# adaLN columns by pairs of feature tiles, with four projection tiles accumulated between their slots

## The chip, the cores and the metric

The kernel runs as one launch on the 8 cores of one Trainium2 chip. Its time is the device time in microseconds of the slowest core. All eight cores run the same program: each computes what all tokens share by itself, and its own 64 of the 512 latent tokens to the end.

## What is computed

One layer of a diffusion trunk over 512 latent tokens and 256 context tokens of 2048 features. What matters here is its first part:

```python
sh1, sc1, g1, sh2, sc2, g2 = ada_mod(c[:, None, :], ada_w[l], ada_b[l])        # silu(c) @ ada_w + ada_b, split in 6
sh1c, sc1c, g1c, sh2c, sc2c, g2c = ada_mod(c_ctx[None, :], ada_w[l], ada_b[l])
hn_lat = rmsnorm(h, norm1_g[l]) * (1.0 + sc1) + sh1
hn_ctx = rmsnorm(hc, norm1_g[l]) * (1.0 + sc1c) + sh1c
pc = jnp.split(hn_ctx @ w_in, IN_OFFSETS, axis=-1)
pl = jnp.split(hn_lat @ w_in, IN_OFFSETS, axis=-1)
```

After it come latent attention, a bidirectional mLSTM, neighbourhood attention, the output matrix, a ConvFFN and the final RMSNorm. Inputs and output are float32.

## The kernel before

Weights come as one stream of slots, 128 x 1024 floats (512 KB) each, on SyncE's DMA queue (L426), into a ring of five places (`RING`). SyncE waits for the place to be free before it issues a slot, and everything behind waits with it. In the stream stand first 64 adaLN slots (`ADA_U` = 8 units of `UQ` = 8 slots; a unit is 512 of the 4096 columns of the first shift and scale), then the 86 slots of the projections, then the output matrix and the FFN. Ahead of the stream the same queue loads the condition and the four pieces of x, transposed (L394, L397).

Head. ScalarE squares the 16 feature tiles of x, TensorE sums them (L492, L493), ScalarE takes the root, VectorE the reciprocal (L1199) and multiplies x by it (L1201). TensorE multiplies each adaLN slot by the two conditions in float32 (L521), two k to a slot, in two banks by turns. After the eight slots of a unit ScalarE copies the rows (L899, `rows_to_turn`), and TensorE turns them to columns (`ada_columns`, L508) after the next unit. A slot is free when TensorE has used it. The shifts of all tiles come first, in units 0 to 3, and the scales in units 4 to 7. VectorE waits for all eight (`col_done`), then adds the bias (L1205) and forms the scale (L1206).

Scaling. Each of the 16 tiles of x gets scale and shift: even tiles on VectorE (L1210), odd ones on GpSimd (L445), the context columns on ScalarE (L900, `scale_context`). For matmuls in the faster float32 format each operand is split into a high and a low half, and three products are summed (high x high, high x low, low x high). ScalarE copies the high half of x (L899), VectorE subtracts for the low half (L1226). At the end two operations zero the halo columns of the halves that lie outside the sequence (L1230, L1231).

Projections. The order is written out by `projection_slots`: 13 shared tiles of 128 output features over all tokens (two slots each: the latent keys 0 and 1, the rope key with the gates, six mLSTM keys, four neighbourhood keys), five own units of 512 features over the core's own 68 tokens (eight slots each), five value units (four slots each). One own slot stands behind each shared or value slot, from the second tile on. A slot goes through three places: ScalarE makes its high half (`high_of`), VectorE its low half (`low_of`, L1215), TensorE uses them (L578, L579 shared, L589 own, L612 value); with the low half its place in the ring is free. There are three places for halves (`SPLIT_B`). Between the low halves VectorE multiplies the remaining 64 adaLN bands, 1 MB each, by the condition row and sums them (`ada`, L1238), from a ring of two that GpSimd's queue fills (L449); it does one per slot, but not for the first slot of an own unit and not where it does the taps of an mLSTM key (`key_taps`, L1248). All these are in one queue of VectorE.

Of the kernel before, what the change touches and what calls it, by code (L numbers as in the profile page):

```python
# [13 lines left out]
P = 128  # L14
# [39 lines left out]
WIN = 512  # L54
# [9 lines left out]
S_MK, S_NK = N_KV + 1, N_KV + 1 + N_MK  # L64
# [17 lines left out]
def projection_slots():  # L82

    slots, own = [], 0
    for kind, units, parts in (("shared", SHARED, SH_Q), ("value", N_VAL, VA_Q)):
        for a in range(units):
            for j in range(parts):
                slots.append((kind, a, j, j == parts - 1))  # L90
                if (kind, a) != ("shared", 0) and own < OWN_U * UQ:
                    u, q = divmod(own, UQ)
                    slots.append(("own", u, q, q == UQ - 1))
                    own += 1
    return slots
# [11 lines left out]
T_PROJ = ADA_U * UQ  # L107
# [54 lines left out]
put_in("normed_high", ("squares", 2, COLS), ("rstd", COLS))  # L162
# [42 lines left out]
def build_program(shapes):  # L205
# [88 lines left out]
    x_rooted, hi_hn, pad_ok = sem("x_rooted"), sem("normed_high_done"), sem("padding_zeroed")  # L294
# [15 lines left out]
    mod_ok, ctx_scaled, odd_scaled = sem("scale_done"), sem("context_scaled"), sem("odd_tiles_scaled")  # L310
# [58 lines left out]

    def turn_bank(u):  # L370

        return 4 + u if u < OWN_EARLY else 3
# [4 lines left out]
                  for s in range(a, z)]  # L377

# [11 lines left out]
    with es, nc.Block() as block:  # L390

        @block.sync
        def _(sp):
            sp.dma_start(cond_in[:, :, :], A["cc"]).then_inc(cc_ld, 16)  # L394
            xT = A["xT"].rearrange("(k p) t -> p k t", p=P)
            for n in range(4):
                sp.dma_start(x[:, 4 * n:4 * n + 4, :], xT[:, 4 * n:4 * n + 4, :]).then_inc(x_ld[n], 16)  # L397
            for n in range(TILES):

                old = n - (RING if n < T_OUT else LATE)  # L400
                if n < T_OUT:
                    if old >= T_PROJ:
                        sp.wait_ge(pl_ok, old - T_PROJ + 1)
                    elif old >= 0:
                        sp.wait_ge(tile_done, old + 1)
# [4 lines left out]
                elif n == T_OUT:  # L410

                    sp.wait_ge(pl_ok, len(PROJ))
# [22 lines left out]
        def _(pool):  # L435
            pool.dma_start(cond[:, :], A["cond"].broadcast_to([P, DM])).then_inc(rows_ld, 16)
            for name, t in CONSTS:
                pool.dma_start(whole(t), A[name]).then_inc(cst_ld, 16)
            for t in range(ADA2):
                if t == 2:  # L440

                    pool.wait_ge(mod_ok, 1)
                    pool.wait_ge(x_rooted, KT)
                    for k in range(1, KT, 2):
# [32 lines left out]
        def _(pe):  # L477
# [33 lines left out]
            for c in range(ADA_U):  # L511
                if c >= 2:
                    pe.wait_ge(row_cp, c - 1)
# [1111 lines left out]
```

## Time and profile before

| | us |
|---|---|
| median of 3 runs | 1273.17 (1273.09 to 1274.32) |
| span of the profiled execution, slowest core (core 5) | 1278.2 |
| spans of the eight cores in it | 1255.9 to 1278.2 |
| TensorE busy | 1119.5 (88%) |
| VectorE busy | 685.0 (54%) |
| ScalarE busy | 477.5 (37%) |
| GpSimd busy | 68.9 (5%) |
| DMA read from HBM | 323.69 MB |

The profile is one execution, recorded on the slowest core; its span is the only time that it gives, and it is 5.0 us above the median of the runs. The page cuts the span into 40 slices of 32 us. Shares of busy time are means over stages that are limited by different things, so the table by stage, the chain of waits and the rows of single engines are what is read. A matmul's record is longer than the pace at which matmuls follow each other: the pace is the difference of two starts.

### The profile page before, as it was taken

What the parts mean: (1) busy time and instruction counts of PE and PEld (TensorE: products, weight loads), DVE (VectorE), ACT (ScalarE), POOL (GpSimd) and SP (SyncE); (2) the same over time, 40 slices, a digit from 0 to 9 for tenths busy, and PEclk for the clock granted to TensorE, in tenths of its full rate; (3) what the DMA queues carried; (4) which work ended last, traced back from release to release, by engine and by line L of the source; (5) the groups of instructions that cost most, each with busy time, mean ns of one, the idle gap of its engine ahead of it and who ended that gap; (6) DMA issues with size and microseconds to landing.
All of it is one profiled execution on the core that took longest, in us unless ns stands there. A gap on an engine that the chain in (4) does not pass through costs nothing.

```text
span 1278.2 us, 16760 instructions; the slowest of 8 cores (1255.9 to 1278.2 us)
## 1 busy us (share of the span) xinstructions
PE 1119.5 (88%) x5902; PEld 742.1 (58%) x5902; DVE 685.0 (54%) x871; ACT 477.5 (37%) x630; POOL 68.9 (5%) x107
## 2 busy tenths in 40 slices
PE   4777599999998998989999899897999999998775
PEld 1211178788887897989964555564555555553211
DVE  0320196657655655552325424687999899871000
ACT  2300262232331221222222113575888888860000
POOL 3000140000000000000010000000000000000000
PEclk9999899999999999999996999898999999999998
DMA  9799928888898998983059113599999999999995
GB/s 272 265 320 319 301 74 293 282 268 275 275 301 274 294 294 284 291 278 122 8 181 309 26 30 136 163 339 327 333 331 329 336 330 329 329 336 330 326 333 187
DMA packets 85170, 333.19 MB, mean 261 GB/s; under 512 B 9400, under 2 KB 13340, under 8 KB 76702
## 3 DMA queue, kind: packets, MB, share of 16 engines
q1 hardware_dynamic: 66768, 241.25, 57.0%
q0 software_dynamic: 12800, 83.00, 21.0%
q10 hardware_dynamic: 5520, 7.87, 1.7%
q8 instruction: 49, 0.80, 0.2%
q14 instruction: 33, 0.27, 0.1%
HBM read 323.69 MB, written 8.39 MB: 260 GB/s over the span
## 4 chain that ended last, share of the span: by engine, by line
PE 49%; DMA 25%; DVE 8%; issue 8%; SPq 6%; ACT 3%; DVEq 0%; ACTq 0%; POOL 0%; POOLq 0%
PE ps L837 16%; DMA ada_ring<-in_ada_rest 13%; PE ps L578 7%; DMA weight_ring<-in_stream 6%; SPq L426 6%; PE ps L612 5%; PE ps L579 4%; PE ps L485 3%; DMA normed<-in_xT 3%; DVE ffn_work L1434 3%; DVE weight_low L1397 2%; PE ps L589 2%; ACT ffn_work L900 2%; PE ps L521 2%; PE ps L486 1%
## 5 line engine op out<-in xcount | busy, mean ns | idle before, releaser
L1238 DVE SCALAR_TENSOR_TENSOR ada_ring<-ada_ring,cond_rows 128x2048 f32<-128x2048 f32 x64 | 146.6, 2291 | 119.9 <-DMA ada_ring<-in_ada_rest 119.9
L899 ACT ACTIVATE projection_high<-weight_ring 128x1024 fp32r<-128x1024 f32 x86 | 90.3, 1058 | 186.9 <-PE ps L612 96.8
L837 PE MATMUL ps<-weight_high,ffn_in_high 128*66 128x512 f32 x352 | 140.4, 399 | 21.5 <-DVE weight_low L1397 14.9
L612 PE MATMUL ps<-projection_high,normed_high 128*128 128x256 f32 x480 | 137.6, 287 | 12.0 <-DVE projection_low L1215 12.0
L837 PE MATMUL ps<-weight_low,ffn_in_high 128*66 128x512 f32 x352 | 139.2, 395 | 0.0
L837 PE MATMUL ps<-weight_high,ffn_in_low 128*66 128x512 f32 x352 | 138.9, 395 | 0.0
L612 PE MATMUL ps<-projection_high,normed_low 128*128 128x256 f32 x480 | 136.8, 285 | 0.0
L612 PE MATMUL ps<-projection_low,normed_high 128*128 128x256 f32 x480 | 136.8, 285 | 0.0
L1215 DVE TENSOR_TENSOR projection_low<-weight_ring,projection_high 128x1024 fp32r<-128x1024 f32 x86 | 104.5, 1221 | 32.8 <-ACT projection_high L899 32.8
L1397 DVE TENSOR_TENSOR weight_low<-late_ring,weight_high 128x1024 fp32r<-128x1024 f32 x86 | 101.9, 1221 | 7.1 <-ACT weight_high L899 6.0
L612 PEld LDWEIGHTS ps<-projection_high,normed_high 128*128 128x128 f32 x480 | 92.6, 193 | 15.5 <-issue 14.6
L578 PE MATMUL ps<-normed_high,projection_high 128*128 128x512 f32 x208 | 84.1, 405 | 14.9 <-DVE normed_low L1226 8.1
L899 ACT ACTIVATE weight_high<-late_ring 128x1024 fp32r<-128x1024 f32 x86 | 89.4, 1062 | 17.1 <-PE ps L837 16.8
L521 PE MATMUL ps<-weight_ring,cond_silu 128*32 128x512 f32 x256 | 66.2, 644 | 31.7 <-DMA weight_ring<-in_stream 31.6
L612 PEld LDWEIGHTS ps<-projection_low,normed_high 128*128 128x128 f32 x480 | 92.6, 193 | 0.4
L612 PEld LDWEIGHTS ps<-projection_high,normed_low 128*128 128x128 f32 x480 | 92.7, 193 | 0.0
L899 ACT ACTIVATE rows_to_turn<-ps 66x512 f32<-66x512 f32 (+2 forms) x43 | 25.1, 584 | 179.1 <-PE ps L521 96.7
L837 PEld LDWEIGHTS ps<-weight_high,ffn_in_high 128*66 128x66 f32 x352 | 48.3, 137 | 60.6 <-issue 31.5
L578 PE MATMUL ps<-normed_low,projection_high 128*128 128x512 f32 x208 | 83.3, 400 | 0.0
L578 PE MATMUL ps<-normed_high,projection_low 128*128 128x512 f32 x208 | 83.0, 399 | 0.0
L837 PEld LDWEIGHTS ps<-weight_high,ffn_in_low 128*66 128x66 f32 x352 | 48.3, 137 | 33.7 <-issue 0.6
L837 PEld LDWEIGHTS ps<-weight_low,ffn_in_high 128*66 128x66 f32 x352 | 48.4, 138 | 29.5 <-issue 0.5
(272 smaller groups left out, 1875.0 us busy)
## 6 DMA issues: line engine op xcount, KB each, us to landing
weight_ring<-in_stream SPq DMA_DIRECT2D x220, 512.0 KB, 8.8
ada_ring<-in_ada_rest POOLq DMA_DIRECT2D x64, 1024.0 KB, 9.0
late_ring<-in_stream SPq DMA_DIRECT2D x122, 512.0 KB, 16.4
spare_ring<-in_stream SPq DMA_DIRECT2D x39, 512.0 KB, 15.4
probs_ring<-in_stream SPq DMA_DIRECT2D x39, 512.0 KB, 16.6
hidden_ring<-in_stream SPq DMA_DIRECT2D x26, 512.0 KB, 15.1
normed<-in_xT SPq DMA_DIRECT2D x4, 1672.0 KB, 28.7
keys<-key_stage ACTq DMA_DIRECT2D x10, 384.0 KB, 6.5
```

Source lines behind the costliest of these rows:

```text
L426: sp.dma_start(slot(n), A["stream"][n]).then_inc(loaded(n)[0], 16)
L485: mm(ps[0:parts, b, :], lhs, rhs[:, 0:SEQ], start=start, stop=stop)
L521: ins = mm(ps[32 * g:32 * g + 32, 4 + c % 2, :], cs[:, k, :], slot_rows(n)[:, kk, :], start=(k < 4), stop=(k >= KT - 4), skip_group_check= ...
L578: mm(ps[:, b, :], wt[:, kk, :], xt[:, k, 0:SEQ], **flags)
L579: ins = mm(ps[:, b + 1, 0:CTX], wt[:, kk, :], xt[:, k, C_CTX:COLS], **flags)
L612: ins = mm(ps[:, b + i // 2, (i % 2) * VW:(i % 2 + 1) * VW], xt[:, k, c0:c0 + P], wt[:, kk, :], start=(k == 0 and n == 0 and i % 2 == 0), ...
L837: ins = mm(ps[0:EXT, u % 2, :], t[:, k, :], w[:, kk, :], start=(k == 0 and i == 0), stop=(k == KT - 1 and i == 2))
L899: return nc.scalar.activation(to, frm, func, scale=scale, **more)
L1215: tt(p_lo[:, q % SPLIT_B, :], slot(T_PROJ + q), p_hi[:, q % SPLIT_B, :].bitcast(F32), ALU.subtract).then_inc(pl_ok, 1)
L1238: stt(ada_ring[:, t % 2, :], ada_ring[:, t % 2, :], 1.0, cond[:, :], ALU.mult, ALU.mult, accum_out=ada_sums[:, t:t + 1]).then_inc(ada_ok, 1)
L1397: tt(w_lo[:, n % SPLIT_D, :], slot(T_OUT + n), w_hi[:, n % SPLIT_D, :].bitcast(F32), ALU.subtract).then_inc(lo_ok, 1)
L1434: ins = stt(y[:, v % 4, m, :], ps[:, 2 + (OUT_U + v) % 2, m * EXT + w:m * EXT + w + OWN], ffc[:, c, w:w + 1], y[:, v % 4, m, :], ALU.mult, ...
```

## The change

The columns of the first shift and scale are ordered anew on the host: unit c now has the shifts of the two feature tiles 2c and 2c+1 and their scales. As soon as the columns of a unit are there, VectorE forms shift and scale of these two tiles and multiplies x by scale and rstd in one operation a piece (latent with own, and context); ScalarE writes the high half with the shift as bias; VectorE adds the shift and subtracts the high half for the low half; the halo mask follows by pairs. The separate multiplication by rstd and GpSimd's scaling are gone.

A ninth slot stands behind the eight adaLN slots of each unit (`HEAD_Q`): the rows of w_in for the unit's two feature tiles, 512 columns wide, that is the first four shared tiles (latent keys 0 and 1, rope key and gates, neighbourhood key 0). TensorE accumulates these four tiles over the eight units (`first_tile`), one tile behind each of the slots q = 4 to 7 of the following unit, and the last unit's four after its columns. They take six banks (ps 0 to 5), so the adaLN rows have one bank (6) and the columns bank 7. The first `shared` slots leave the list, and 78 remain; the mLSTM keys now come last of the shared tiles; and ahead of each of the first eight wide slots stand two own slots.

Further: TensorE waits for all constants before its first matmul, and does the sums of squares in fours between the slots of unit 0; the pieces of x are issued ahead of slots 2, 4, 6 and 8; the condition row and the remaining adaLN bands are loaded only after units 5 and 6 have their scales, and the silu of that row comes after the copies of the first four tiles.

```diff
+                for _ in range(2 if wide < UQ else 1):
+                    if own < OWN_U * UQ:
+                        u, q = divmod(own, UQ)
+                        slots.append(("own", u, q, q == UQ - 1))
+                        own += 1
                 slots.append((kind, a, j, j == parts - 1))
-                if (kind, a) != ("shared", 0) and own < OWN_U * UQ:
-                    ...
+                wide += 1
...
+HEAD_Q = UQ + 1
+T_PROJ = ADA_U * HEAD_Q
...
@@ sync
             for n in range(TILES):
+                if n in (2, 4, 6, 8):
+                    i = n // 2 - 1
+                    sp.dma_start(x[:, 4 * i:4 * i + 4, :], xT[:, 4 * i:4 * i + 4, :]).then_inc(x_ld[i], 16)
                 old = n - (RING if n < T_OUT else LATE)
                 if n < T_OUT:
                     if old >= T_PROJ:
-                        sp.wait_ge(pl_ok, old - T_PROJ + 1)
+                        sp.wait_ge(pl_ok, FIRST_U + old - T_PROJ + 1)
                     elif old >= 0:
-                        sp.wait_ge(tile_done, old + 1)
+                        u, q = divmod(old, HEAD_Q)
+                        if q < UQ:
+                            sp.wait_ge(tile_done, ada_slots(u, q))
+                        else:
+                            sp.wait_ge(pl_ok, u + 1)
...
@@ tensor
+            def first_tile(v, t):
+                pe.wait_ge(pl_ok, v + 1)
+                w_hi_v, w_lo_v = (s[:, v % SPLIT_B, :].rearrange(...)[:, :, t * P:(t + 1) * P] for s in (p_hi, p_lo))
+                for kk in range(FIRST_K):
+                    k = FIRST_K * v + kk
+                    pe.wait_ge(hn_ok, k + 1)
+                    for i, (wt, xt) in enumerate(((w_hi_v, x_hi), (w_hi_v, x_lo), (w_lo_v, x_hi))):
+                        mm(ps[:, t, :], wt[:, kk, :], xt[:, k, 0:SEQ], start=first, stop=last)
+                        ins = mm(ps[:, 4 + t // 2, half], wt[:, kk, :], xt[:, k, C_CTX:COLS], ...)
+                if t == FIRST_T - 1:
+                    ins.then_inc(p_used, 1)
             for c in range(ADA_U):
+                if c >= 1:
+                    pe.wait_ge(row_cp, c)
                 for q in range(UQ):
+                    ada_rows(c, q)
+                    if c == 0 and q % 2 == 1:
+                        sums_of_squares(4 * (q // 2), 4 * (q // 2) + 4)
+                    if c >= 1 and q == 0:
+                        ada_columns(c - 1)
+                    if c == 1 and q == 0:
+                        pe.wait_ge(root_ok, 2)
+                    if c >= 1 and q >= UQ - FIRST_T:
+                        first_tile(c - 1, q - (UQ - FIRST_T))
             ada_columns(ADA_U - 1)
+            for t in range(FIRST_T):
+                first_tile(ADA_U - 1, t)
...
                     if a == 0 and j == 0:
-                        pe.wait_ge(sh_read, SHARED - N_MK)
+                        pe.wait_ge(mk_taps, N_MK)
...
@@ scalar
+                go(rows_sb[:, c % 2, :], ps[:, 6, :], ACT.Copy).then_inc(row_cp, 1)
+                high_of(c)
+                for k in range(FIRST_K * c, FIRST_K * (c + 1)):
+                    act.wait_ge(scaled, k + 1)
+                    s = shift_at(k)
+                    go(x_hi[:, k, 0:C_CTX], x[:, k, 0:C_CTX], ACT.Identity, mod1[:, s, 0:1])
+                    go(x_hi[:, k, C_CTX:COLS], x[:, k, C_CTX:COLS], ACT.Identity, mod1[:, s, 1:2]).then_inc(hi_hn, 1)
...
@@ vector
+            for c in range(ADA_U):
+                ...
+                dve.wait_ge(col_done, c + 1)
+                dve_done(dve, tt(mod1[:, unit_c, :], ps[:, 7, ...], each(ada_b[:, unit_c], 2), ALU.add))
+                stt(scl1[:, two, :], mod1[:, scales, :], 1.0, each(g1col[:, two], 2), ALU.add, ALU.mult).then_inc(mod_ok, 1)
+                dve.wait_ge(mod_ok, c + 1)
+                for k in ks:
+                    for i, side in enumerate(sides):
+                        ins = stt(x[:, k, side], x[:, k, side], scl1[:, k, i:i + 1], rstd[:, side], ALU.mult, ALU.mult)
+                    ins.then_inc(scaled, 1)
+                for k in ks:
+                    dve.wait_ge(hi_hn, k + 1)
+                    s = shift_at(k)
+                    for i, side in enumerate(sides):
+                        ins = stt(x_lo[:, k, side], x[:, k, side], mod1[:, s, i:i + 1], x_hi[:, k, side].bitcast(F32), ALU.add, ALU.subtract)
+                    ins.then_inc(hn_ok, 1)
+                low_of(c)
+                dve.wait_ge(hn_ok, FIRST_K * (c + 1))
+                tt(x_hi[:, two, at_own], ...)
+                tt(x_lo[:, two, at_own], ...).then_inc(own_ok, 1)
```

## Rows read from the trace of the kernel before

**Rows 1.** The page, 40 slices: busy tenths of TensorE and of the DMA engines.
```profile
PE   4777599999998998989999899897999999998775
DMA  9799928888898998983059113599999999999995
```
**Rows 2.** Busy time by stage: sum and mean by engine, granted clock, DMA share, GB/s.
```profile
52.00:154.30 102.30, 70.86 (x300) 18.09 (x300) 20.12 (x17) 5.73 (x9) 0.00 (x0) 0.95 0.99 314
154.30:182.90 28.60, 20.51 (x96) 16.53 (x97) 27.27 (x31) 23.87 (x35) 16.41 (x8) 0.82 0.30 98
182.90:644.30 461.40, 442.68 (x2878) 390.99 (x2876) 264.91 (x247) 118.63 (x133) 34.98 (x66) 0.99 0.77 248
```
**Rows 3.** Timeline of ScalarE, 57 to 153 us: first and last of eight row copies.
```profile
57.84 0.60 ACT L899 ACTIVATE rows_to_turn<-ps 128x512 f32<-128x512 f32 x1 [6.33 <-PE ps L521]
...
152.44 0.60 ACT L899 ACTIVATE rows_to_turn<-ps 128x512 f32<-128x512 f32 x1 [13.10 <-PE ps L521]
```
**Rows 4.** Timeline of TensorE: start, time, operation, idle before it and who ended it.
```profile
72.16 1.05 PE L508 MATMUL ps<-pick_condition,rows_to_turn 128*128 128x2 f32 x8
73.14 1.05 PE L521 MATMUL ps<-weight_ring,cond_silu 128*32 128x512 f32 x4
...
160.12 0.77 PE L578 MATMUL ps<-normed_high,projection_high 128*128 128x512 f32 x1 [5.91 <-DVE normed_low L1226]
...
162.17 0.63 PE L578 MATMUL ps<-normed_high,projection_high 128*128 128x512 f32 x1
...
165.99 0.40 PE L578 MATMUL ps<-normed_low,projection_high 128*128 128x512 f32 x1
...
167.04 0.39 PE L578 MATMUL ps<-normed_low,projection_high 128*128 128x512 f32 x1
```
**Rows 5.** Chain that ended last, 347 to 560 us: first and last of sixteen transfers.
```profile
349.60 9.71 DMA ada_ring<-in_ada_rest
...
526.34 12.65 DMA ada_ring<-in_ada_rest
```
**Rows 6.** Waits, 154.3 to 644.3 us: total, times, longest.
```profile
PE ps L612 <- DVE projection_low L1215: 12.0, 6, 2.7
...
PE ps L578 <- DVE projection_low L1215: 6.7, 5, 2.0
```
**Rows 7.** Timeline of GpSimd: issue of the last small load.
```profile
10.19 0.57 POOL L438 DMA_DIRECT2D valid<-in_valid  x1
```
**Rows 8.** DMA issues, 0 to 20 us: size, us from issue to landing.
```profile
valid<-in_valid POOLq DMA_DIRECT2D x1, 34.0 KB, 13.0
```
**Rows 9.** Chain that ended last, 45 to 60 us: start, time, what.
```profile
44.76 0.86 PE ps L492 x2
...
46.16 0.86 PE ps L492 x2
...
50.05 3.29 DMA weight_ring<-in_stream
```
**Rows 10.** Timeline of VectorE, 0 to 230 us.
```profile
57.10 15.12 DVE L1201 TENSOR_TENSOR normed<-normed,rstd 128x836 f32<-128x836 f32 x16
...
154.95 0.58 DVE L1210 TENSOR_SCALAR normed<-normed,scale_first,mod_first 128x580 f32<-128x580 f32 x1
```
**Rows 11.** Groups by line, 154.3 to 644.3 us: busy us, mean ns of one, idle before.
```profile
L1215 DVE TENSOR_TENSOR projection_low<-weight_ring,projection_high 128x1024 fp32r<-128x1024 f32 x86 | 104.5, 1221 | 32.8 <-ACT projection_high L899 32.8
...
L1226 DVE TENSOR_TENSOR normed_low<-normed,normed_high 128x836 fp32r<-128x836 f32 x16 | 17.0, 1100 | 1.0 <-ACT normed_high L899 1.0
...
L1248 DVE SCALAR_TENSOR_TENSOR key_stage<-ps,ml_conv,key_stage 128x511 f32<-128x511 f32 (+1 forms) x24 | 14.2, 614 | 24.2 <-ACT key_stage L900 22.9
L899 ACT ACTIVATE normed_high<-normed 128x836 fp32r<-128x836 f32 x16 | 14.1, 889 | 1.3 <-DVE normed L1210 1.3
...
L900 ACT ACTIVATE normed<-normed,mod_first,scale_first 128x256 f32<-128x256 f32 x16 | 9.3, 590 | 0.0
```
**Rows 12.** Busy time in 160 to 165 us; the third number from the end is the granted clock.
```profile
160.00:165.00 5.00, 4.88 (x15) 4.24 (x16) 5.00 (x6) 5.00 (x9) 5.00 (x3) 0.50 0.02 7
```

More of the change, by code:

```diff
@@ L82, in projection_slots @@
 def projection_slots():
-    slots, own = [], 0
-    for kind, units, parts in (("shared", SHARED, SH_Q), ("value", N_VAL, VA_Q)):
-        for a in range(units):
+    slots, own, wide = [], 0, 0
+    for kind, first, units, parts in (("shared", FIRST_T, SHARED, SH_Q), ("value", 0, N_VAL, VA_Q)):
+        for a in range(first, units):
             for j in range(parts):
+                for _ in range(2 if wide < UQ else 1):
[3 more added lines that the diff above has]
+                        own += 1
                 slots.append((kind, a, j, j == parts - 1))
-                if (kind, a) != ("shared", 0) and own < OWN_U * UQ:
-                    u, q = divmod(own, UQ)
-                    slots.append(("own", u, q, q == UQ - 1))
-                    own += 1
+                wide += 1
     return slots
@@ L368, in build_program, with shift_at @@
     OUTER = (0, 2)
+    def shift_at(k):
+        return WT * (k // FIRST_K) + k % FIRST_K
     def turn_bank(u):
@@ L498, in _, with sums_of_squares @@
             pe.wait_ge(cst_ld, 16 * len(CONSTS))
+            def sums_of_squares(a, z):
+                for k in range(a, z):
+                    pe.wait_ge(sq_ok, k + 1)
+                    mm(ps[:, 0, :], ones[:, :], sq[:, k % 2, 0:512], start=(k == 0), stop=(k == KT - 1))
+                    mm(ps[:, 1, 0:COLS - 512], ones[:, :], sq[:, k % 2, 512:COLS], start=(k == 0), stop=(k == KT - 1)
+                       ).then_inc(sq_used, 1)
             def slot_rows(n):
@@ new lines, in first_tile @@
+            def first_tile(v, t):
+                pe.wait_ge(pl_ok, v + 1)
+                w_hi_v, w_lo_v = (s[:, v % SPLIT_B, :].rearrange("p (k c) -> p k c", c=WIN)[:, :, t * P:(t + 1) * P] for s in (p_hi, p_lo))
+                for kk in range(FIRST_K):
+                    k = FIRST_K * v + kk
+                    pe.wait_ge(hn_ok, k + 1)
+                    for i, (wt, xt) in enumerate(((w_hi_v, x_hi), (w_hi_v, x_lo), (w_lo_v, x_hi))):
+                        first, last = (k == 0 and i == 0), (k == KT - 1 and i == 2)
+                        mm(ps[:, t, :], wt[:, kk, :], xt[:, k, 0:SEQ], start=first, stop=last)
+                        half = slice(t % 2 * CTX, (t % 2 + 1) * CTX)
+                        ins = mm(ps[:, 4 + t // 2, half], wt[:, kk, :], xt[:, k, C_CTX:COLS], start=(first and t % 2 == 0), stop=last,
+                                 skip_group_check=True)
+                if t == FIRST_T - 1:
+                    ins.then_inc(p_used, 1)
@@ L967, in _ @@
                     own_by_features(a - 1)
+                if kind == "value" and a == 0 and j == 0:
+                    key_silu(N_MK - 1)
                 if kind == "value" and a == N_VAL - 1 and j == 0:
@@ L1233, in ada @@
+            for q in range(SPLIT_B):
+                low_of(FIRST_U + q)
             def ada(t):
@@ L1260, in _ @@
                 kind, a, j, last = PROJ[q - LAG]
-                if kind == "shared" and last and S_MK <= a < S_NK:
+                if kind == "shared" and last and a >= S_MK:
                     key_taps(a - S_MK)
```

224 lines of the change are left out of this document (107 added, 117 removed).

## The prediction

> **What bounds the kernel now.** I read the page first: TensorE's digits are 4 to 7 in the first five of 40 slices, and there the DMA digits are at 7 to 9 [rows 1]. The table by stage then separates three regimes [rows 2]. From 52.0 to 154.3 us the first 64 weight slots of adaLN stream in: DMA share 0.99, 314 GB/s, VectorE and ScalarE almost idle. From 154.3 to 182.9 the DMA share is 0.30 and VectorE is busy 27.27 of 28.60 us: scale, shift and split of 16 feature tiles, in which TensorE does one shared tile, two slots. From 182.9 to 644.3 the other 84 projection slots run, TensorE mostly full. From 644.3 on nothing in the diff touches the order of the work.
>
> The rows of ScalarE's row copies tell the pace of the first stage: eight copies from 57.84 to 152.44, so 94.6/7 = 13.5 us a unit of eight slots, or 1.7 us a slot [rows 3]. TensorE needs about 1.0 us of each: the columns of a unit start at 72.16, the next slot at 73.14, and the same holds for a slot beside other work, 0.98 to 1.05 us [rows 4]. So there is a gap of 0.7 us a slot, some 5.5 us a unit, in which the change wants to put 8.4 us of projection. So not all of it can be free.
>
> The chain of waits shows a second bound, in the projections: from 349.6 on it goes through the ring of two buffers for the other adaLN rows. Sixteen of its transfers start between 349.60 and 526.34; each cycle is landing, VectorE's multiplication and a new issue, (526.34 - 349.60)/15 = 11.8 us for two transfers, 5.9 us each [rows 5]. TensorE hides nearly all of it, because before it needs such a transfer only every 5 to 6 us: over both stages it waits 12.0 + 6.7 us for the low halves that stand behind those transfers in VectorE's queue [rows 6].
>
> **Prices.** A slot of a shared tile is eight k of six matmuls: in the rows at full clock one k takes 167.04 - 165.99 = 1.05 us [rows 4], so 8.4 us. A value slot has the same number of moving columns, 8.4. An own slot has two k with 512 moving columns where a shared k has 768: 2 x 1.05 x 512/768 = 1.40. The 84 slots after 182.9 are 44 wide and 40 own: 44 x 8.4 + 40 x 1.4 = 425.6 us of the 461.4; 17 of the rest are waits on low halves [rows 6], 19 are transposes, the latents, the gates and spells of low clock.
>
> **The change, part by part.**
>
> 1. Head of the kernel. TensorE now waits for all constants before its first matmul. The last small load is issued at 10.2 us and takes 13.0; without the row of conditions ahead of it 0.7 us earlier, and with less beside it, so 20 to 23, taken 21 [rows 7, 8]. Then it does eight slots (8 x 1.0) and sixteen sums of squares (1.4 each, 44.76 to 46.16 in the chain) [rows 9]: 21 + 8 + 22.5 = 51.5. Before, the last three begin at 44.76, so they end at 49.0, and root and reciprocal take until 57.1 [rows 10], 8.0 us; so 59.5 after. The x pieces that now stand behind slots 2 to 8 on SP's queue come in time for this: 11 MB at 314 GB/s is 35 us. The columns of unit 0 are ready by then, so VectorE starts unit 0 at 59.5.
>
> 2. The chain of one unit. This decides. The ring has five slots and a unit has nine, the ninth being the projection slot, which is freed only when its low half is taken. Slot q = 4 of unit c+1 lies in the place of the ninth slot of unit c. So SP's queue stands, with all later loads behind it, until the low half of unit c is done; that is the last step of VectorE's chain on the columns of unit c; those come only after slot q = 0 of unit c+1. From the end of the columns:
>  - mod and scale 0.7 (columns' end at 154.3 to the first scale at 154.95) [rows 10].
>  - Scale of two tiles. Before, 836 columns of two tensors take 1.10, and a scalar_tensor_tensor of 511 is 0.61 [rows 11], so 836 about 1.0 by columns. Two pieces (580 + 256) I take at 1.1 a tile: first 1.8, second 2.9.
>  - ScalarE's high half with bias, two pieces: before 0.59 for 256 and 0.89 for a plain copy of 836 [rows 11]; 580 with a bias 0.8. So 1.35 a tile: 3.25 and 4.6.
>  - Low half: the first at 4.4, the second from 4.7 to 5.8, then the low half of the slot, 1.22 [rows 11]: 7.0. SP issues at 7.1.
>  - Landing on a queue that had gone idle: issued 50.05, 3.29 us [rows 9], and 0.1 to TensorE: 3.4. So slot 4 is there at 10.5.
>  - TensorE: slots 1 to 3 fill the first 3 us, then it idles 7.5. From 10.5: slot 4 (1.05), first tile 2.1, three times slot and tile (3.1), slot 0 of the next unit 1.0, columns 1.0. That is 10.5 + 1.05 + 2.1 + 9.3 + 2.0 = 24.95 us. The three loads behind slot 4 land at 1.7 each, ahead of TensorE's 3.1, so transfers don't bind further.
>  - Clock. After the 5.91 us without a matmul before 160.12 the granted clock is 0.50 from 160 to 165, the lower of its two levels [rows 4, 12]; the first k there takes 162.17 - 160.12 = 2.05 us, twice the 1.05 at 165.99 [rows 4]. Five us at half speed cost 2.4 us. I take this in each unit (none is the other end): P = 27.3.
>
>  The Trainium skill (TensorE: Matmul & The Clock Gate, "HAM oscillation — how this bites in real kernels") tells of a kernel that alternates short bursts of matmuls with waits for a transfer and starts each burst on the slow clock. The trace agrees in kind, by the spell above. By that rule the clock falls in every unit; without it the sum is the second rival's.
>
>  Unit 7 has no next slot 0, then the wait of 7.1 us for its own halves, four tiles 8.4 and the clock 2.4: -1.0 + 7.1 + 8.4 + 2.4 = 16.9. End of the four tiles: 59.5 + 7 x 27.3 + 16.9 = 267.5.
>
> 3. What that replaces: 182.9, with one tile done. Three more tiles are six wide slots, 50.4, so the point that answers to it before is 233.3. The head loses 34.
>
> 4. Taken away: sixteen multiplications by rstd (57.10 on), which lay under the slots' transfers [rows 10], worth nothing; GpSimd's eight scalings and ScalarE's context scalings, which were part of the 28.6 us already counted in point 3. The masks now come in pairs behind the low half of a slot, about 0.4 us, under TensorE's tiles.
>
> 5. Projections: 78 slots, 38 wide and 40 own: 319 + 56 = 375 of work, and the 19 as before. Order: two own slots now come ahead of each of the first eight wide ones. These 24 slots are 8 x (2.8 + 8.4) = 90 us for TensorE, but VectorE wants 21 adaLN transfers in them. At 5.9 each, less about 8 for two that lie ready, that is 116: 26 us of waits, mostly as low halves that come late. The next 48 slots are 24 x 9.8 = 235 us for 40 transfers, 236: even, so I take 4 us for jitter; the bounds are 0 and the 17 of before. Value unit 0 now waits for the taps of the last ML key tile (ScalarE 1.0, four taps at 0.61 [rows 11], less an own slot of 1.4 that covers): 3, at most 9 if VectorE stands in a transfer. Waits 26 + 4 + 3 = 33. ScalarE has four tiles' copies and the silu of the condition row ahead of its next high half: at 0.89 for 836 columns [rows 11] that is 3.6 and 2.2, with a table load about 8 us; the three slots already split cover 11.2. The last adaLN transfer now belongs to the slot four from the end; behind it 33.6 us of slots hide the small tables and the squares. Both cost nothing.
>  Sum: 375 + 19 + 33 = 427. End of projections 267.5 + 427 = 694.5, before 644.3: +50.
>
> The profiled execution has a span of 1278.2 us, 5.0 above the median of the runs, 1273.2. So the span would be 1328 and the time 1273.2 + 50 = 1323.
>
> **Rivals.**
>  - Clock stays up (chance 0.2). For it: the short gaps of the first stage leave it high, PE digits of 7 with long waits between [rows 1]; against it: the 5.9 us gap [rows 4, 12]. It gives back 8 x 2.4 = 19 us: 1304.
>  - The other side, faster (0.1): the free place in the ring comes in time. If the halves of unit c are done while slots 0 to 3 of the next unit run, a unit costs what TensorE does in it, 8 x 1.0 + 1.0 + 8.4 = 17.4 us, and the head ends at 59.5 + 121.8 + 14.5 = 196. Then -22: 1251. It decides at the chain of 7.1 + 3.4 us against three slots, 3 us: the chain would have to shrink to less than a third, or the slot would have to be freed elsewhere. The idle engines of the first stage speak for it, the in-order queue of SP against it. In this case the change does what its words say, projections between slots at the pace of the stream.
>  - The ring of two transfers slows further (0.1), as the stream's own demand rises by half in the first 24 slots. The first critical transfer takes 9.71 us and the last 12.65 [rows 5]; a cycle of 13 us, 6.5 each, gives 64 x 6.5 - 8 + 37 = 445 for the projections, +18: 1341.
>  - That the change doesn't do what it says is in part the forecast: tiles are accumulated between slots, but not in the gaps that the transfers left, as the transfers stop for them.
>
> **How the numbers follow.** Forecast 0.6, clock 0.2, faster 0.1, slower ring 0.1. The time is the likeliest case, 1323. Its own bounds: a slot at 0.7 instead of 1.0 beside matmuls gives 7 x 2 back and waits of 17 instead of 33 give 16, down to 1293 together with some of the clock; a chain one us longer (7), landing at 4.4 (7), 9 for the taps (6) and a slower ring bring 1350. Range 1288 to 1350; the faster rival is left out. What this kernel's measurement can tell from no change is about 0.2%: faster 0.1, same 0.02, slower 0.88.
>
> **What would show it.** Right: in the profile after, ScalarE's row copies 25 to 28 us apart; one gap of 7 to 8 us a unit on TensorE, released by a transfer of the ring; SP's queue waiting for VectorE's low half; DMA share near 0.55 where it was 0.99; granted clock at half behind each gap; first own slot near 267; waits for the low half some 30 us among the first 24 slots. Wrong: copies 17 us apart (faster rival), a clock at 1.00 throughout (second), or low halves on time there. If VectorE's chain is much shorter than 7 us, step 2 fails first.

## The result, and the profile after

| | before | after |
|---|---|---|
| median, us | 1273.74 (1273.09 to 1275.07) | 1341.63 (1339.33 to 1342.94, 4 runs) |
| ratio | | 1.0519 (95%: 1.0497 to 1.0542) |
| span of the profiled execution, us | 1278.2 | 1337.7 |
| spans of the eight cores in it | 1255.9 to 1278.2 | 1323.5 to 1337.7 |

The change makes the kernel 68 us slower; the prediction was 1323, 50 us slower. The two spans differ by 59.5. The other 8 us are where the two executions stand in the spread of the runs: before's span is 4.5 above the median of this table, after's profiled run, 1339.33, is 2.3 below its own and 1.6 above its span. In some executions of any kernel the cores of one die have a lower granted clock than those of the other and take some per cent longer; the times below leave such executions out, but for one range that is called one of five executions, and in the last experiment, where cores 4 to 7 are so throughout, spans and stages are those of cores 0 to 3.

The page of the changed kernel, 40 slices of 33 us; the answer to [rows 1], with the granted clock:

```profile
PE   4556777487879998999999899897999999999775
...
PEclk9877888789889998999999699988999999999999
DMA  9455445548886887998715812289999999999995
```

The stream that kept the first five slices at digits 7 to 9 [rows 1] is at 4 and 5 through eight slices, and the granted clock, 7 to 8 tenths there, is below full speed.

The table by stage, the answer to [rows 2]. The columns are those of [rows 2]; the rows from 147.00 to 171.00 are one unit of the head, cut fine:

```profile
59.50:147.00 87.50, 56.73 (x255) 31.19 (x252) 19.59 (x38) 11.55 (x18) 0.00 (x0) 0.77 0.52 162
147.00:155.00 8.00, 2.10 (x15) 0.56 (x14) 6.58 (x13) 2.31 (x4) 0.00 (x0) 0.97 0.00 0
155.00:159.00 4.00, 0.40 (x2) 0.22 (x4) 0.00 (x0) 0.00 (x0) 0.00 (x0) 0.50 0.84 253
159.00:163.00 4.00, 4.00 (x12) 2.16 (x9) 0.00 (x0) 0.00 (x0) 0.00 (x0) 0.50 1.02 416
163.00:167.00 4.00, 4.00 (x17) 2.46 (x16) 0.00 (x0) 0.00 (x0) 0.00 (x0) 0.78 0.38 136
...
279.20:400.00 120.80, 98.41 (x474) 76.28 (x473) 72.36 (x64) 34.87 (x40) 10.57 (x20) 0.92 0.79 275
400.00:507.00 107.00, 102.25 (x564) 84.96 (x563) 69.67 (x74) 32.97 (x36) 7.40 (x14) 1.00 0.78 273
507.00:640.50 133.50, 132.09 (x1022) 124.86 (x1022) 83.26 (x72) 32.78 (x38) 12.16 (x23) 0.98 0.87 291
640.50:706.90 66.40, 65.01 (x533) 62.96 (x532) 30.64 (x32) 13.73 (x19) 4.79 (x9) 1.00 0.39 139
706.90:1337.70 630.80, 553.91 (x2548) 300.38 (x2546) 371.82 (x574) 309.25 (x431) 7.08 (x10) 0.96 0.82 270
```

The page and these rows are of the slowest core, core 3. Eight us without one byte (DMA share 0.00) while VectorE works 6.58 of them; then 4 us in which the loads come and TensorE nearly stands; then 8 in which it works at a granted clock of 0.50 and, in part, 0.78. The four tiles end at 279.3 and the projections at 706.9, against 233.3 and 644.3. From there on 630.8 us are left, before 633.9: all of the loss lies in the head and the projections.

ScalarE's row copies, first, second and last of eight, the answer to [rows 3]:

```profile
53.41 0.60 ACT L953 ACTIVATE rows_to_turn<-ps 128x512 f32<-128x512 f32 x1
...
84.23 0.60 ACT L953 ACTIVATE rows_to_turn<-ps 128x512 f32<-128x512 f32 x1 [20.81 <-PE ps L541]
...
258.22 0.60 ACT L953 ACTIVATE rows_to_turn<-ps 128x512 f32<-128x512 f32 x1 [21.93 <-PE ps L541]
```

(258.22 - 84.23)/6 = 29.0 us a unit; 13.5 before. The other cores have 27.3 to 29.0. TensorE's timeline through one unit, the answer to [rows 4]:

```profile
146.21 1.05 PE L531 MATMUL ps<-pick_condition,rows_to_turn 128*128 128x2 f32 x8
147.19 1.91 PE L541 MATMUL ps<-weight_ring,cond_silu 128*32 128x512 f32 x12
158.60 1.92 PE L541 MATMUL ps<-weight_ring,cond_silu 128*32 128x512 f32 x4 [9.50 <-DMA weight_ring<-in_stream]
...
164.59 1.12 PE L541 MATMUL ps<-weight_ring,cond_silu 128*32 128x512 f32 x4
...
167.93 1.05 PE L541 MATMUL ps<-weight_ring,cond_silu 128*32 128x512 f32 x4
```

Columns (TensorE's turning of the rows), the three slots that are in the ring, and then 9.50 us of nothing, ended by a transfer. Slot 4 and its tile at the low clock take 164.59 - 158.60 = 5.99 us, the next pair 167.93 - 164.59 = 3.34.

What went on meanwhile stands on VectorE's timeline, and in the chain of waits (its last line):

```profile
147.37 0.17 DVE L1275 TENSOR_TENSOR mod_first<-ps,ada_bias 128x8 f32<-128x8 f32 x1 [21.36 <-PE ps L531]
...
147.91 2.35 DVE L1282 SCALAR_TENSOR_TENSOR normed<-normed,scale_first,rstd 128x580 f32<-128x580 f32 x4
150.50 2.35 DVE L1288 SCALAR_TENSOR_TENSOR normed_low<-normed,mod_first,normed_high 128x580 fp32r<-128x580 f32 x4 [0.24 <-ACT normed_high L954]
152.76 1.22 DVE L1266 TENSOR_TENSOR projection_low<-weight_ring,projection_high 128x1024 fp32r<-128x1024 f32 x1
```

```profile
154.06 4.41 DMA weight_ring<-in_stream
```

Shift and scale, the scaling and the low half of two tiles, and last the low half of the slot that holds the place; 153.98 minus the columns' end at 147.1 is 6.9 us. The load that SyncE then issues takes 4.41 us to land. That SyncE stood for this low half is in its own waits, 60 to 280 us; L432 is its wait for the place of a ninth slot:

```profile
SPq L432 <- DVE projection_low L1266: 94.9, 8, 21.6
```

The landing is not the same everywhere. In the six units from 84 us on it takes 5.13, 4.54, 4.41, 3.27, 3.45 and 5.68 us on core 3; on cores 1 and 7 it takes 3.2 to 3.4 in every unit, and a unit 27.4 and 27.5 us. From the chain of core 3, and then of core 1:

```profile
183.33 3.27 DMA weight_ring<-in_stream
...
238.81 5.68 DMA weight_ring<-in_stream
```

```profile
174.57 3.25 DMA weight_ring<-in_stream
...
229.15 3.42 DMA weight_ring<-in_stream
```

TensorE's waits up to 279 us, and from 279 to 400 (the first 24 slots of the projections):

```profile
PE ps L541 <- DMA weight_ring<-in_stream: 68.0, 7, 10.8
PE ps L541 <- DMA valid<-in_valid: 18.1, 1, 18.1
PE ps L554 <- DVE projection_low L1266: 7.0, 1, 7.0
...
PE ps L632 <- DVE projection_low L1266: 16.9, 6, 4.0
PE ps L643 <- DVE projection_low L1266: 5.5, 4, 2.1
```

Seven gaps, one in each unit after the first, are 68.0 us. That this is also what the kernel lost is chance: before, too, TensorE waited for the stream, 31.6 us in 44 pieces. In the projections the low halves are late by 22.4 us; before they were late by 18.7 in both stages together [rows 6].

### The profile page after: what moved, and what is told of

Same layout as the page of the kernel before. It is cut to its first block, busy times and chain, and to the rows that moved or that the text cites. A ratio compares the mean times of both kernels' runs of the same rounds, so it can differ in the third digit from the quotient of the medians.

```text
span 1337.7 us, 16886 instructions; the slowest of 8 cores (1323.5 to 1337.7 us)
## 1 busy us (share of the span) xinstructions
PE 1130.7 (85%) x5902; PEld 748.1 (56%) x5902; DVE 688.7 (51%) x923; ACT 474.1 (35%) x634; POOL 52.5 (4%) x99
## 4 chain that ended last, share of the span: by engine, by line
PE 57%; DMA 16%; DVE 11%; issue 7%; ACT 5%; SPq 2%; POOL 1%; ACTq 0%; DVEq 0%; POOLq 0%
PE ps L891 15%; PE ps L666 10%; DMA ada_ring<-in_ada_rest 8%; PE ps L554 4%; DMA late_ring<-in_stream 4%; PE ps L632 4%; PE ps L541 3%; PE ps L507 3%; DVE ffn_work L1500 3%; SPq L453 2%; DMA weight_ring<-in_stream 2%; PE ps L938 2%; PE ps L556 2%; DVE weight_low L1463 2%; PE ps L633 2%
## 5 line engine op out<-in xcount | busy, mean ns | idle before, releaser
L541 PE MATMUL ps<-weight_ring,cond_silu 128*32 128x512 f32 x256 | 63.4, 689 | 89.6 <-DMA weight_ring<-in_stream 68.0
L632 PE MATMUL ps<-normed_high,projection_high 128*128 128x512 f32 x144 | 59.3, 412 | 17.7 <-DVE projection_low L1266 17.7
L541 PEld LDWEIGHTS ps<-weight_ring,cond_silu 128*32 128x32 f32 x256 | 9.4, 115 | 110.6 <-issue 110.5
```

Source lines behind the costliest of these rows:

```text
L541: ins = mm(ps[32 * g:32 * g + 32, 6, :], cs[:, k, :], slot_rows(n)[:, kk, :], start=(k < 4), stop=(k >= KT - 4), skip_group_check=True)
L632: mm(ps[:, b, :], wt[:, kk, :], xt[:, k, 0:SEQ], **flags)
```

## The experiments

Each is an edit of the changed kernel unless it says otherwise. Times are medians, ratios are against the kernel before in the same series; its median there was 1273.9 us (for the order on VectorE, the 40 matmuls, the place of the tiles, and the own slots in the changed kernel), 1272.9 (for fewer bands) or 1270.9 (for the others but the last), so times of different series differ by up to 3 us from that alone. A stage is read from the profile of the slowest core, and, where it says so, as the median of the eight cores of that execution.

**The order on VectorE.** The theory: the ninth slot holds its place in the ring until the end of the chain on the columns. The low half of that slot needs no columns, so it can be done ahead of them.

```diff
+                low_of(c)
                 dve.wait_ge(col_done, c + 1)
...
-                low_of(c)
                 dve.wait_ge(hn_ok, FIRST_K * (c + 1))
```

> The changed kernel, with one step moved: VectorE takes the low half of unit c's ninth slot before it waits for the unit's columns, no longer after the halves of x. Nothing else differs. Ring theory: the 9.5 us gap of TensorE before slot q = 4 is the place in the ring that this low half frees. Freed early, slot 4 is there in time, the first tile waits only for the first half of x, 5.2 us behind the columns, and a unit costs 5.2 + 2.2 + 3 x 3.3 + 2.0 = 19.3 us where it is 29.2. Seven units give 69 us back: about 1272 us, the same as the kernel before. Rival, the chain from columns to halves: TensorE would wait for the halves of x anyway, and the low half of the slot is only the last 1.2 us of that chain; then a unit loses at most 1.2 us and the time is 1333 or more.

1281.4 us, ratio 1.0069 (1.0038 to 1.0101), 9 us above the expectation. One line moved gives back 60 of the 68 us: the place in the ring is the cause of the loss. The waits for the ring fall from 68.0 to 19.9 us, a unit takes 20.7 (row copies 79.12 to 203.09, six units), and the own slots start at 220.8. What remains of the gap:

```profile
149.66 1.92 PE L541 MATMUL ps<-weight_ring,cond_silu 128*32 128x512 f32 x4 [2.97 <-DMA weight_ring<-in_stream]
```

Still a transfer, and still the low clock behind it (1.92 us for the slot). The projections take 428.3 us, as in the changed kernel, though they begin 58 us earlier.

**The clock.** 40 short matmuls that touch no result stand behind slot q = 3 of each unit, and fill the gap.

```diff
+                    if c >= 1 and q == UQ - FIRST_T - 1:
+                        pe.wait_ge(mod_ok, c)
+                        for _ in range(40):
+                            mm(ps[:, 7, 256:384], ones[:, :], ones[:, :], start=True, stop=True, skip_group_check=True)
```

> The changed kernel, with 40 small float32 matmuls of ones (128 x 128, into an unused part of bank 7, after VectorE has read the columns) behind slot q = 3 of units 1 to 7, where TensorE stands idle; they last some 8.5 us and touch no result. Clock theory: slot 4 and the first tile run at the lower clock because of the gap before them, 1.92 + 4.1 us where they take 1.0 + 2.2 at full clock, 2.9 us a unit. Kept busy, they cost the full-clock time and the kernel 20 us less, about 1321, with the ring's wait unchanged. Rival: the lower clock comes from something else (the kind of work, the load of the chip) or the added matmuls delay slot 4: 1342 or more.

1326.8 to 1393 us in five executions, ratio 1.048 (1.031 to 1.065): so wide a spread decides nothing. So it went again, with 36:

> e2_warm once more, with 36 added matmuls for 40, since the time of e2 was spread from 1327 to 1393 and its profile disturbed on one die, while in its rows slot 4 and the first tile took 3.3 us for the 6.1 of the changed kernel and a unit 27.2 us for 29.0. Clock theory: 7 x 1.8 = 13 us less than the changed kernel, 1329. Rival: no gain, 1342.

1327.1 and 1329.0 us, ratio 1.0435 (1.0353 to 1.0518). TensorE's timeline of the execution with 1329.0 (36 matmuls leave 72 records):

```profile
115.86 8.30 PE L575 MATMUL ps<-ones 128*128 128x128 f32 x72
...
126.13 1.05 PE L541 MATMUL ps<-weight_ring,cond_silu 128*32 128x512 f32 x4 [1.96 <-DMA weight_ring<-in_stream]
127.11 0.51 PE L554 MATMUL ps<-normed_high,projection_high 128*128 128x512 f32 x1
```

The slot after the gap takes 1.05 us where it took 1.92. A unit takes 27.8 us on this core, and in the median of the eight cores 26.8 where the changed kernel has 27.9; the own slots start at 262.4 in the median, 10.2 us before the 272.6 of the changed kernel, and the projections take the same, 428.9 for 428.7. The difference of the two ratios, 1.0519 - 1.0435, is 11 us. The interval just meets that of the changed kernel (1.0497 to 1.0542), so the time alone would not settle it; the rows do. So the low clock, which the gaps bring about, is worth some 10 us of the 68, not the 20 and the 13 expected.

**Where the tiles stand.** On top of the first experiment the four tiles come by twos behind q = 6 and 7, so that more slots run before the low halves of x are needed.

```diff
-                    if c >= 1 and q >= UQ - FIRST_T:
-                        first_tile(c - 1, q - (UQ - FIRST_T))
+                    if c >= 1 and q >= UQ - 2:
+                        for t in (2 * (q - UQ + 2), 2 * (q - UQ + 2) + 1):
+                            first_tile(c - 1, t)
```

> e1_low_first, and besides the four tiles stand by twos behind slots q = 6 and 7 where they stood one behind each of q = 4 to 7, so that the halves of x are ready when TensorE comes to them. Theory: nothing of VectorE's chain is left on TensorE's path, and a unit costs its work, 8 x 1.0 + 1.0 + 4 x 2.2 = 17.8 us, 1.5 less than in e1: about 1262 us, below the kernel before. Rival: slots 5 and 6 are loaded into places that become free only at slots 0 and 1 of the same unit, and land 4.4 us later, so transfers bind: 19 us a unit or more, 1272 as e1 or above.

1291.8 us, ratio 1.0137 (1.0088 to 1.0187), where 1262 was expected. The interval meets that of the first experiment, but the own slots start 10 us later than there (226.2 for 216.2, medians of the eight cores). The waits for the ring rise from 19.9 to 27.4 us, in 14 pieces, two a unit: I read this as slots that come without tiles between them and so catch up with the stream. So read, the tiles are the cover for the transfers.

**The high half too.** On top of the first experiment ScalarE makes the high half of the ninth slot ahead of the row copies (`high_of(c)` above its wait for `tile_done`).

> e1_low_first, and ScalarE too makes the high half of unit c's ninth slot before it waits for the rows of unit c, no longer behind their copy. In e1 TensorE still waits 3.0 us before slot 4 (for the transfer, issued only when the low half was done), and slot 4 runs at the lower clock behind that gap. Ring theory: with both halves made as soon as the slot has landed, slot 4 is loaded when slot 7 of the unit before is used, and only the first half of x holds the first tile, 4.6 us behind the columns. A unit costs 4.6 + 2.3 + 3 x 3.3 + 2.0 = 18.8 us where e1 has 20.7: 13 us less than e1, 1268, and now below the kernel before. Rival: transfers land late in any case, as the ring is five slots deep and each slot takes 4.4 to 6 us to land; then nothing changes, 1281.

1287.9 us, ratio 1.0123 (1.0077 to 1.0169). 13 us less than the first experiment were expected, and nothing was gained. The waits for the ring are nearly gone, and another has their place:

```profile
PE ps L554 <- DVE normed_low L1289: 20.2, 7, 4.6
...
PE ps L541 <- DMA weight_ring<-in_stream: 4.4, 3, 1.7
```

Slot 4 no longer waits, but its tile does, 2.6 us in each of six units and 4.6 before the last four tiles, for the low halves of x: the chain of columns, scale, high and low half takes as long as before. Under the late transfer, 2.97 us, lay a second wait of nearly the same length. The unit is 20.4 us in the median of the cores for 20.0 in the first experiment, and the projections take 434.7 for 428.4; why they got longer stays open.

**The constants.** On top of that TensorE waits for the constants only before its first columns.

> e6_halves_first, and TensorE waits for the constants only before the first columns, not before its first slot. In the changed kernel it stands until 18.1 us for the last small load. Expected: the first slots run at 6 us, the sums of squares follow the pieces of x (11 MB by 38 us), and VectorE begins unit 0 some 7 us earlier: 7 us less than e6, 1261. Rival: the sums are paced by x and by ScalarE's squares in any case; then 1 to 2 us.

1285.3 us, ratio 1.0103 (1.0048 to 1.0158), where 1261 was expected. The 19.4 us of waiting for constants disappear from TensorE's list, and other waits have their place: 12.3 for ScalarE's squares of x, where it was 2.7, and one of 7.8 for the stream. Unit 0 starts no earlier. The two intervals overlap.

**The order of own slots.** In the changed kernel the doubled own slots are spread over the stage instead of standing in its first 24 slots.

```diff
-                for _ in range(2 if wide < UQ else 1):
+                for _ in range(2 if wide % 4 == 1 else 1):
```

> The changed kernel, with only the order of the own slots altered: the eight extra own slots stand at every fourth wide slot (in the 30 first) and no longer all in the first eight. Theory: VectorE's adaLN transfers, 5.5 to 6 us each through a ring of two, bind while two own slots stand ahead of each wide one; there TensorE waits 22.4 us for low halves. Spread, each stretch needs a transfer every 5 us at least, most of that wait goes, about 12 us less: 1330. Rival: 64 transfers have to pass before the end of the projections wherever the own slots stand, the waits only move: 1340 to 1344.

1337.2 us, ratio 1.0485 (1.0432 to 1.0538). On the slowest core the projections take 430.3 us, and the waits for low halves have moved from the own and shared slots to the value slots (10.3 us there). But the eight cores have 418.4 to 432.1, and their median is 423.7, where the changed kernel has 428.7. On top of the kernel with the later constants the same edit gave 1278.2 us, 1.0060 (1.0025 to 1.0096):

> e8_halves_consts with the own slots spread as in e4. If the own order costs the 4 us that e4 showed, 4 us less than e8; if it only moves waits, the same as e8.

Between the two kernels that is 7 us, with intervals that overlap. The slowest core has 431.8 us of projections, the median of the eight 421.6, where the kernel without the edit has 430.4. So twice the typical core got shorter, by 5 and 9 us, and the slowest of an execution hid it.

**Fewer bands in the projections.** The condition row is loaded at once, and one or two of the remaining adaLN bands are multiplied in each unit of the head, while its stream has room. The edit shown is that of the two-band case. Both cases stand on top of the last kernel, and the third run has two bands in the changed kernel itself.

```diff
-            pool.wait_ge(mod_ok, FIRST_U - 2)
...
-            pool.wait_ge(mod_ok, FIRST_U - 1)
+            pool.wait_ge(mod_ok, 1)
...
+                if c >= 1:
+                    for n in range(2):
+                        ada(2 * (c - 1) + n)
...
-            t = 0
+            t = 2 * (FIRST_U - 1)
```

> e9_halves_consts_spread, and the condition row and the remaining adaLN bands are no longer held back: VectorE does one band (1 MB, 2.3 us) at the end of each of units 1 to 7, so seven of the 64 are done before the projections. Own slots first until last value slot take 427 to 435 us in the changed kernel and in e1, e4, e6 and e9, whatever the head does and wherever the own slots stand. Theory: that stage is as long as its 64 bands through the ring of two let it be, 5.9 us each; with 57 it is up to 7 x 5.9 = 41 us shorter by the ring, and then TensorE's own work bounds it: 375 + 19 = 394 us and some waits, 400 to 410. The head has DMA share 0.69 and VectorE a third busy, and gets a few us longer. 20 us less than e9: 1260, below the kernel before. Rival: the stage is bound by TensorE and by the slots' own chain, and the bands only cost in the head: 1280 or more.

> e11 with two bands a unit, 14 before the projections. If bands bind still after seven, some 5 to 10 us less than e11; but a unit then moves 4.7 + 2.1 = 6.8 MB, 21.7 us at 314 GB/s, more than the 20.3 us it lasts, so the head gets 10 us longer: about even with e11, 1255 to 1270.

> The changed kernel as it is, its ring's wait included, and only the bands moved: two in each of units 1 to 7. The gaps of its head leave room for them (DMA share near 0.5). Theory of the bands: the projections get 30 to 40 us shorter, the head stays within 7 us: about 1310. Rival: no gain, 1341.

With one band: 1272.0 us, ratio 0.9982 (0.9949 to 1.0014), the best of all and the same as before. With two: 1277.4, 1.0050 (1.0017 to 1.0084). Two bands in the changed kernel itself: 1338.0, 1.0499 (1.0463 to 1.0536), no gain that the time shows. Expected were 1260, 1255 to 1270 and 1310. The slowest cores have projections of 430.5, 431.0 and 421.2 us. The medians of the eight cores say more:

| | own slots start, us | projections, us |
|---|---|---|
| changed kernel | 272.6 | 428.7 |
| changed kernel, two bands a unit in the head | 279.5 | 420.9 |
| own slots spread (kernel with the later constants) | 215.7 | 421.6 |
| the same, one band a unit | 214.2 | 419.8 |
| the same, two bands a unit | 224.6 | 414.9 |

In the second row every one of the eight cores (418.7 to 422.1) lies below every one of the first (427.2 to 434.6). So 14 bands fewer make this stage 8 us shorter, and the head pays 7 for them. TensorE's waits in the projections of the changed kernel with two bands a unit:

```profile
PE ps L631 <- DVE projection_low L1265: 15.7, 8, 5.9
...
PE ps L642 <- DVE projection_low L1265: 4.7, 2, 3.9
```

20.4 us of late low halves in own and shared slots, where there were 23.2 (22.4 of them in the first 24 slots); the 2.8 of the value slots are down to 0.3. In this code VectorE does one band behind each slot until all are done, so a band done in the head removes one from the end of the stage, not from its crowded first 24 slots. What the bands cost there these kernels had not tested. The next does.

**No transfers of bands.** One band is loaded, and VectorE does all 64 multiplications on it, in the same places and of the same length; the kernel leaves out the other 63 bands, and its sums with them.

```diff
-            for t in range(ADA2):
-                if t >= 2:
-                    pool.wait_ge(ada_ok, t - 1)
-                pool.dma_start(ada_ring[:, t % 2, :], A["ada_rest"][t]).then_inc(ada_ld[t % 2], 16)
+            pool.dma_start(ada_ring[:, 0, :], A["ada_rest"][0]).then_inc(ada_ld[0], 16)
```

> The changed kernel without the transfers of the remaining adaLN bands: one band is loaded, and VectorE does all 64 multiplications on it, in the same places and of the same length, so these sums are not the reference's. The projections of the changed kernel take 427.6 us (279.3 to 706.9), and TensorE waits 22.4 us for low halves in the first 24 slots, where VectorE waits 38.3 us for bands. If the step of the prediction for this stage is right, that the order of the slots asks for bands sooner than they land, these waits go, with most of the 7 to 9 us of the later ones: the stage takes 398 to 405 us and the kernel about 1315 us (1308 to 1320). The rival is that the stage has another limit: every kernel run so far took 427 to 435 us there, with own slots spread, with one or two bands a unit done in the head or none. Its limit is then VectorE's own work or the ring of the stream, the waits stay at 15 us or more, the stage at 420 or more and the kernel at 1332 or above.

1317.9 us. The time itself has nothing beside it to be held against. The spans of cores 0 to 3 are 1295.2 to 1303.8 us, in the changed kernel 1324.1 to 1337.7. The projections take 397 us on each of the four (265.9 to 663.1 on core 0); in the changed kernel 428 to 435. Core 0, the stretch that answers to the row of 279.20 above, and TensorE's waits in the projections:

```profile
265.80:386.60 120.80, 113.79 (x610) 90.88 (x609) 86.09 (x79) 41.86 (x48) 0.00 (x0) 1.00 0.41 139
```

```profile
PE ps L629 <- DVE projection_low L1263: 5.9, 4, 1.8
PE ps L663 <- DVE key_stage L1313: 4.0, 1, 4.0
PE ps L640 <- DVE projection_low L1263: 1.0, 1, 1.0
```

In the changed kernel VectorE had waited for bands in that stretch:

```profile
DVE ada_ring L1303 <- DMA ada_ring<-in_ada_rest: 38.3, 18, 5.7
```

610 matmul records in the time of 474, the clock at 1.00 where it was 0.92, and 6.9 us of late low halves for 22.4. VectorE's own 64 multiplications are all still there, so it is the transfers: 15.5 us of waits, up to 0.08 x 120.8 = 9.7 us of clock (an estimate) that these waits had cost, and some 5 us later on, 30 in all. Whether they cost it only as VectorE waits for them, or also by slowing the stream beside them, this kernel doesn't separate.

The same kernel shows what the bands do in the head. In the last unit of the changed kernel GpSimd loads its first two, at 233.11 us, and there the load of slot 4 takes 5.68 to 6.62 us to land on cores 0, 3, 5 and 6. Without them it takes 3.2 to 3.8 on every core. From the chain of core 3, to be held against its 5.68:

```profile
238.26 3.36 DMA weight_ring<-in_stream
```

## Why the prediction came out as it did

The direction, the place and the mechanism of the loss were right, and the time lies in the range; the size missed by 18 us. By its steps:

1. **Head.** Unit 0 predicted to start at 59.5; VectorE's first `mod_first` is at 59.25. The number is right with some luck, as two terms cancel: the constants were there at 18.1 us, not 21, and the pieces of x, said to come in time, held ScalarE's squares up twice, by 3.70 and 3.28 us. The first of them:

```profile
35.41 1.69 ACT L953 ACTIVATE squares<-normed 128x836 f32<-128x836 f32 x2 [3.70 <-DMA normed<-in_xT]
```

2. **The chain of one unit.** This is the step that failed in size: P was put at 27.3 us and is 29.0 on the slowest core, which over seven units is 11.9 of the 12.4 us by which the end of the projections was missed (694.5 against 706.9). The halves were done after 6.9 us, against 7.0. The term of the landing was mis-sized: it was put at 3.3 us [rows 9] in every unit, and is 4.4 in the mean of six units on core 3, from 3.27 to 5.68. On cores 1 and 7, where it is 3.2 to 3.4 throughout, a unit takes 27.4 and 27.5 us, and four of the eight cores start their own slots at 265.9 to 267.8, the predicted 267.5; the kernel's time is that of the others. In the last unit the two bands loaded beside it make the difference, as the last experiment shows, a term that the step did not have; in the earlier ones the cause is open. The low clock cost 5.99 - 3.15 = 2.8 us, not 2.4, in the unit shown, and a slot with its tile 3.3, not 3.1. So slot 4 starts at 11.4 us, not 10.5 (+0.9), its pair is +0.4 and the three next +0.6: 1.9 in the unit shown, 1.7 in the mean. The range had the landing of 4.4 as a bound. The gap itself is 8.4 to 10.8 us, not 7 to 8, since slots 1 to 3 take 1.9 us and not 3; that moves nothing behind it. The tail of unit 7 is 279.3 - 59.25 - 7 x 29.0 = 17.0, against 16.9.
3. **What it replaces** (233.3) and **4. what was taken away:** the rest of the kernel is 3.1 us shorter than before, so nothing of it came to count elsewhere. Right within that.
5. **Projections.** 427 us predicted, 427.6 measured. The waits for low halves in the first 24 slots: 26 against 22.4; for the taps 3 against 4.0; later 4 against 3.6. That transfers of bands make these waits was an argument then, and was shown only by the last experiment. What the step did not say is that these waits also cool the clock (0.92 over 121 us). That cost stood in the 19 us of transposes, gates and low clock which it took over from before, and the sum came out.

So of the 18 us, 12.4 are the late end of the projections, -3.1 the shorter rest, and 8.4 are no step: where the two profiled executions stand in the spread of their runs (section on the result).

**The rivals.** That the clock stays up fell: it is at 0.50 behind each gap, and the experiment that kept it up gained some 10 us, where the rival's price was 19. The rule of the Trainium skill on TensorE (TensorE: Matmul & The Clock Gate, "HAM oscillation — how this bites in real kernels") describes this pattern, short bursts of matmuls that start slow behind waits for a transfer, and the trace agrees, in seven units of seven. The slower ring of bands fell: 427.6, not 445. The faster rival fell as the kernel stands, and its condition was right: with the ninth slot freed in time a unit takes 20.7 us, and 18.7 in the best kernel, against its 17.4. Its end was not: it counted -22 for the kernel, and the best variant gains nothing. The slowest core of that variant reaches its own slots at 213.4, 20 us ahead of the 233.3 of before, and then needs 430.5 us to the end of the projections (419.8 in the median of its cores), where before needed 411. The gain is given back there. On that core the waits for low halves are 22.7 us and the mean clock is 0.96, before 18.7 and 0.98; the rest stays open.

**Open.** Why the load of slot 4 takes 4.4 to 5.7 us in the earlier units on some cores and 3.2 to 3.4 on others, and whether an order that gives the first 24 slots fewer bands (VectorE passing over them there) would bring a kernel under the time of before, were not tried.

## What to carry to other kernels

When a buffer ring is shared by two kinds of data, write down who frees each place and what that engine does in between: one slot whose release stands last in VectorE's order stopped the whole stream for 9.5 us a unit, and one moved line gave 60 us back. A stall on TensorE has a second price in its clock (here some 10 us for 68 us of gaps), and behind it there may be a second wait of nearly the same length. Before an experiment is read as a verdict on a resource, check that it takes load off the stretch where the wait is: doing bands earlier took them mostly from the wrong end of the stage. And read a stage on all cores: the slowest core of an execution is picked for being long, and here it hid differences of 5 to 9 us in the median of the cores.

## What was not expected

- The first 512 KB load on a queue that had stood idle landed in 3.2 to 3.4 us on two cores in every unit, and in 3.3 to 5.7 on another, in the same program.
- Some 19 us of waiting for constants on TensorE were worth nothing: x and the stream came no earlier.
- The 78 slots of the projections took 428 to 429 us in the median of the cores in the changed kernel and in the first experiment, though they started at 273 and at 216 us, and 397 without the transfers of bands.
